# k, v and the queries of pairs 0 and 1 projected from one row of x and weights for each k tile

## The diff under test

The order of transfers at the start, the storage for them and the order of the first projections change:

- x and the weights of k, q of pair 0, v and q of pair 1 are laid side by side in memory. For each of the 8 k tiles a partition reads one row of 3,648 bytes (for k tile 0 in two parts: x with k and q of pair 0, then v and q of pair 1). Before, x came in rows of its own, in six transfers, and q of pair 1 was a unit by itself.
- TensorE computes four projections for each k tile instead of three. It starts with the products of high parts, which wait for the high copies alone, and takes the low parts behind them. The last two k tiles are taken projection by projection.
- In the loop whole queries two pairs ahead are projected, and not two halves.
- The matmuls on constants at the start go from 16 to 9. The weight space of the first rows serves as four of seven raw buffers afterwards (six before). VectorE takes the low part of q of pair 2 from GpSimd.

```diff
 LATE = 4
-FIRST = ("k", "q0", "v")
-ORDER = ([("e", t) for t in range(KT // 2)] + [("q", j) for j in range(1, PAIRS)] + [("p", 0)]
+FIRST = ("k", "q0", "v", "q1")
+ORDER = ([("e", t) for t in range(KT // 2)] + [("q", j) for j in range(2, PAIRS)] + [("p", 0)]
          + [("o", n) for n in range(KT)] + [("p", 1)] + [("g", k) for k in range(KT)] + [("ug", 0), ("uu", 0)]
          + [u for f in range(1, NF - LATE + 1) for u in (("ug", f), ("uu", f), ("d", f - 1))]
          + [u for f in range(NF - LATE + 1, NF) for u in (("ug", f), ("uu", f))] + [("d", f) for f in range(NF - LATE, NF)])
 UNIT = {name: u for u, name in enumerate(ORDER)}
-EARLY = KT // 2 + 1
-X_PARTS = [(0, 1), (1, 2), (2, 4), (4, 6), (6, 7), (7, 8)]
-RAW = 6
+EARLY = KT // 2
+NX = 400
+W_PARTS = [(0, 0, 2 * P), (0, 2 * P, HALF)] + [(k, 0, HALF) for k in range(1, KT)]
+NPRE = NX + len(FIRST) * P
+RAW_OWN = 3
+RAW = RAW_OWN + EARLY
 SPLIT = 6
-WARM_START, WARM_LN1 = 16, 5
+WARM_START, WARM_LN1 = 9, 5
 ACTS = LATE
 SUMS_FROM = 6
...
-        raw = [new(f"raw{i}", [P, 1024]) for i in range(RAW)]
         split = [[new(f"w{i}{part}", [P, 1024], F32R) for part in ("h", "l")] for i in range(SPLIT)]
-        x_raw = new("x_raw", [P, KT, NK])
+        pre = new("pre", [P, KT, NPRE])
+        x_raw, w_pre = pre[:, :, NX - NK:NX], pre[:, :, NX:NPRE]
+        raw = [halves(new(f"raw{i}", [P, 1024])[:, :]) for i in range(RAW_OWN)] + [w_pre[:, 2 * t:2 * t + 2, :] for t in range(EARLY)]
...
+        def early_split(i, part):
+
+            k, first, end = W_PARTS[i]
+            return split[k // 2][part][:, k % 2 * HALF + first:k % 2 * HALF + end]
+
+        def early_raw(i):
+
+            k, first, end = W_PARTS[i]
+            return w_pre[:, k, first:end]
+
+        def parts_of(k):
+
+            return sum(tile <= k for tile, _, _ in W_PARTS)
+
+        def raw_of(u):
+
+            return raw[(u - EARLY) % RAW]
+
+        def landed(u):
+
+            return raw_in[(u - EARLY) % RAW], 16 * ((u - EARLY) // RAW + 1)
+
+        def q_after(j):
+
+            return j + 2 if j < PAIRS - 3 else PAIRS - 1 if j == PAIRS - 2 else None
 
...
             def load(u):
                 kind, i = ORDER[u]
-                if RAW <= u < RAW + EARLY:
-                    sp.wait_ge(early_lo, 2 * (u - RAW + 1))
-                elif u >= RAW:
+                if EARLY + RAW_OWN <= u < EARLY + RAW:
+                    sp.wait_ge(early_lo, parts_of(2 * (u - EARLY - RAW_OWN) + 1))
+                elif u >= EARLY + RAW:
                     sp.wait_ge(*low_done(u - RAW))
-                sp.dma_start(raw[u % RAW][:, :], weights[kind](i)).then_inc(raw_in[u % RAW], 16)
-
-            def load_early(u, first, end):
-                kind, n = ORDER[u]
-                s = slice(early_part(u, first).start, early_part(u, end - 1).stop)
-                sp.dma_start(raw[u][:, s], weights[kind](n)[:, s]).then_inc(early_in[u][first], 16)
-
-            def load_x(first, end):
-                sp.dma_start(x_raw[:, first:end, :], xT[:, first:end, :]).then_inc(x_in[first], 16)
-
-            for i in range(2):
-                load_x(*X_PARTS[i])
-                load_early(0, i, i + 1)
+                sp.dma_start(raw_of(u), halves(weights[kind](i))).then_inc(landed(u)[0], 16)
+
+            for i, (k, first, end) in enumerate(W_PARTS):
+                s = slice(NX + first if first else 0, NX + end)
+                sp.dma_start(pre[:, k, s], first_in[k][:, s]).then_inc(pre_in[i], 16)
+            load(EARLY)
             sp.dma_start(cols[:, C_G1:C_END], columns[:, C_G1:C_END]).then_inc(cols_in, 16)
             sp.dma_start(table[:, T_QS:T_END], tables[:, T_QS:T_END]).then_inc(scale_in, 16)
-            for t in (1, 2):
-                load_x(*X_PARTS[t + 1])
-                load_early(t, 0, 2)
-            load_early(3, 0, 2)
-            load_x(*X_PARTS[4])
-            load_x(*X_PARTS[5])
-            for i in range(2):
-                load_early(4, i, i + 1)
+            load(EARLY + 1)
             sp.dma_start(sink_b[:, :, :].rearrange("p a j -> p (a j)"), sinks[0, :].partition_broadcast(P)).then_inc(sinks_in, 16)
             sp.dma_start(hal[0:HR, :], halo_tables[:, :]).then_inc(hal_in, 16)
-            load(EARLY)
             sp.dma_start(table[:, 0:T_QS], tables[:, 0:T_QS]).then_inc(table_in, 16)
-            load(EARLY + 1)
+            load(EARLY + 2)
             sp.dma_start(p_raw[:, :, :], pT_in[:, :, :]).then_inc(p_in, 16)
-            load(EARLY + 2)
+            load(EARLY + 3)
             sp.dma_start(cols[:, 0:C_G1], columns[:, 0:C_G1]).then_inc(conv_in, 16)
-            for u in range(EARLY + 3, UNIT["o", 0]):
+            for u in range(EARLY + 4, UNIT["o", 0]):
                 load(u)
...
             def first_units():
 
-                outs = (bank[B_K][:, 0:NK], q_bank(0)[:, 0:NQ], bank[B_V][:, 0:NK])
-                for k in range(KT):
-                    w = split[k // 2]
-                    pe.wait_ge(early_lo, k + 1)
+                outs = (bank[B_K][:, 0:NK], q_bank(0)[:, 0:NQ], bank[B_V][:, 0:NK],
+                        q_bank(1)[:, 0:NQ])
+
+                def product(k, n, a, b, start=False, stop=False):
+                    m = (k % 2 * len(outs) + n) * P
+                    return pe.matmul(outs[n], split[k // 2][a][:, m:m + P], xs[b][:, k, NK - outs[n].shape[-1]:NK],
+                                     start=start, stop=stop, skip_group_check=True)
+
+                for i, (k, first, end) in enumerate(W_PARTS[:-2]):
+                    part = range(first // P, end // P)
+                    pe.wait_ge(x_hi, k + 1)
+                    pe.wait_ge(early_hi, i + 1)
+                    for n in part:
+                        product(k, n, 0, 0, start=k == 0)
                     pe.wait_ge(x_lo, k + 1)
-                    for n, o in enumerate(outs):
-                        m = (k % 2 * len(outs) + n) * P
-                        last = mm3(o, [w[i][:, m:m + P] for i in range(2)], [xs[i][:, k, NK - o.shape[-1]:NK] for i in range(2)],
-                                   k == 0, k == KT - 1)
-                        if n == len(outs) - 1 and k % 2 == 1:
-                            last.then_inc(w_used, 1)
-                        elif k == KT - 1:
-                            last.then_inc(early_ps, 1)
+                    for n in part:
+                        product(k, n, 0, 1)
+                    pe.wait_ge(early_lo, i + 1)
+                    for n in part:
+                        last = product(k, n, 1, 0)
+                    if k % 2 == 1:
+                        last.then_inc(w_used, 1)
+                for n in range(len(outs)):
+                    for k in (KT - 2, KT - 1):
+                        pe.wait_ge(x_lo, k + 1)
+                        pe.wait_ge(early_lo, parts_of(k))
+                        product(k, n, 0, 0)
+                        product(k, n, 0, 1)
+                        last = product(k, n, 1, 0, stop=k == KT - 1)
+                    last.then_inc(*((w_used, 1) if n == len(outs) - 1 else (early_ps, 1)))
 
             def tokens(x, first, n):
                 return [lambda k, i=i: x[i][:, k, first:first + n] for i in range(2)]
 
             def project_q(j, first, end):
 
-                if j == 1:
-                    pe.wait_ge(early_lo, 2 * EARLY - (end < KT))
-                elif first == 0:
+                if first == 0:
                     pe.wait_ge(q_lo, j - 1)
                     pe.wait_ge(*low_done(UNIT["q", j]))
...
             keep_warm(WARM_START)
             first_units()
-            project_q(1, 0, KT // 2)
 
             for j in range(PAIRS - 1):
                 scores(j)
-                if j == 0:
-                    turn_v()
-                project_q(j + 1, KT // 2, KT)
-                if j + 2 < PAIRS:
-                    project_q(j + 2, 0, KT // 2)
+                if j < PAIRS - 3:
+                    project_q(j + 2, 0, KT)
+                elif j == PAIRS - 3:
+                    project_q(PAIRS - 1, 0, KT // 2)
+                    embed(0, 0, 0)
                 else:
-                    for k in range(2):
-                        embed(0, 0, k)
+                    project_q(PAIRS - 1, KT // 2, KT)
+                    embed(0, 0, 1)
                 if j >= 1:
                     weigh_v(j - 1)
                     turn_rden(j - 1)
+                else:
+                    turn_v()
                 turn_prob(j)
 
...
-            def high_early(u, i):
-                sc.wait_ge(early_in[u][i if u in (0, EARLY - 1) else 0], 16)
-                s = early_part(u, i)
-                copy(split[u][0][:, s], raw[u][:, s]).then_inc(early_hi, 1)
+            def high_early(i):
+                sc.wait_ge(pre_in[i], 16)
+                copy(early_split(i, 0), early_raw(i)).then_inc(early_hi, 1)
 
 
             sc.wait_ge(ones_ok, 1)
             sc.activation(hesink[0:HR, :], ones[0:HR, 0:KV], ACT.Exp)
-            for k in range(KT):
```

(104 more changed lines are left out.)

## The program it belongs to

```python
def sliding_window_attention(x, w_qkv, b_qkv, sinks, w_o):   # H=16 heads, KVH=2, HD=64, BLOCK=WINDOW=128
    qkv = x @ w_qkv + b_qkv
    q, k, v = jnp.split(qkv, [H * HD, (H + KVH) * HD], axis=-1)
    ...                                       # each block of 128 queries sees its own and the previous 128 keys
    logits = scores * HD ** -0.5 - slopes * dist        # masked to 0 <= dist < 128
    m = jnp.maximum(jnp.max(logits, -1, keepdims=True), sink)
    pexp = jnp.exp(logits - m)
    probs = pexp / (jnp.sum(pexp, -1, keepdims=True) + jnp.exp(sink - m))
    return (probs @ v) @ w_o

def reference(x, p, ...):                     # DEPTH = 1, x (1, 2048, 1024), all float32
    x = layer_norm(ALPHA * x + sliding_window_attention(x, ...), ln1_g, ln1_b)
    ple = (p @ ple_w) * sigmoid(x @ ple_gate_w + ple_gate_b)
    h = causal_depthwise_conv(x @ ffn_w_up, conv_w, conv_b)      # 3 taps, 2 * 2816 channels
    g, u = jnp.split(h, 2, axis=-1)
    ffn = (gelu(g) * u) @ ffn_w_down
    return layer_norm(ALPHA * x + ffn + ple, ln2_g, ln2_b)
```

## Where the time went without the edit

| what | before |
|---|---|
| time, median of three (us) | 329.68 (328.74 to 342.57) |
| the profiled execution's own time (us) | 329.38 |
| its span on the slowest core, core 5 (us) | 327.6 |
| spans of the other cores (us) | 324.8 to 327.3 |
| TensorE busy (share of the span) | 314.9 us (96%) |
| VectorE / ScalarE / GpSimd busy | 66% / 56% / 59% |
| mean DMA rate over the span | 170 GB/s |

### Profiler output for the unedited kernel

How to read it: one execution, slowest core, us unless ns; L and a number is a source line. 1 busy time by engine, 2 the same in 40 slices (tenths; PEclk the granted TensorE clock), 3 DMA queues, 4 the chain that set the end, 5 groups by cost and what they waited for, 6 DMA issues and landing times.

```text
span 327.6 us, 5932 instructions; the slowest of 8 cores (324.8 to 327.6 us)
## 1 busy us (share of the span) xinstructions
PE 314.9 (96%) x2245; PEld 288.3 (88%) x2245; DVE 214.9 (66%) x398; ACT 182.0 (56%) x344; POOL 191.9 (59%) x100
## 2 busy tenths in 40 slices
PE   8699999999999999999999999999999999999991
PEld 8698888867999788999999999999999999999981
DVE  2546666765996655457665597688679668644465
ACT  4447887788530733895555555555555555556400
POOL 1005535413963341999997777776666666698800
PEclk9789999999999999999999999999999999999998
DMA  7996931212839068656666555555555555582003
GB/s 176 288 328 188 270 120 64 72 58 68 255 131 283 37 123 327 190 173 180 207 181 196 199 182 173 192 174 175 189 178 184 195 192 195 192 249 74 0 2 128
DMA packets 17196, 55.57 MB, mean 170 GB/s; under 512 B 2304, under 2 KB 3472, under 8 KB 17168
## 3 DMA queue, kind: packets, MB, share of 16 engines
q1 hardware_dynamic: 17168, 55.19, 52.9%
HBM read 54.13 MB, written 1.05 MB: 168 GB/s over the span
## 4 chain that ended last, share of the span: by engine, by line
PE 87%; ACT 4%; DVE 3%; DMA 2%; issue 1%; POOL 1%; SPq 1%; DVEq 1%; ACTq 0%
PE bank L324 27%; PE bank L325 26%; PE bank L326 26%; DMA raw<-w_first 2%; PE bank L381 2%; PE bank L403 2%; PE bank L419 2%; ACT prob L695 1%; POOL w5l L1190 1%; PE bank L538 1%; PE bank L502 1%; PE bank L427 1%; PE bank L519 1%; DVE prob L898 1%; DVEq L866 0%
## 5 line engine op out<-in xcount | busy, mean ns | idle before, releaser
L838 ACT ACTIVATE tap<-bank,cols 128x256 f32<-128x256 f32 x44 | 25.0, 568 | 67.2 <-PE bank L326 67.2
L1190 POOL TENSOR_TENSOR w5l<-raw,w5h 128x1024 fp32r<-128x1024 f32 x13 | 38.3, 2947 | 27.0 <-ACT w5h L674 26.9
L1125 DVE SCALAR_TENSOR_TENSOR tap<-bank,cols,tap 128x256 f32<-128x256 f32 x44 | 21.2, 483 | 43.9 <-ACT tap L838 43.4
L1190 POOL TENSOR_TENSOR w1l<-raw,w1h 128x1024 fp32r<-128x1024 f32 x13 | 33.2, 2556 | 25.5 <-ACT w1h L674 25.5
L1190 POOL TENSOR_TENSOR w4l<-raw,w4h 128x1024 fp32r<-128x1024 f32 x13 | 33.2, 2556 | 17.4 <-ACT w4h L674 17.3
L1190 POOL TENSOR_TENSOR w2l<-raw,w2h 128x1024 fp32r<-128x1024 f32 x14 | 41.0, 2929 | 4.1 <-ACT w2h L674 4.1
L326 PE MATMUL bank<-x1h,w5l 128*128 128x258 f32 x88 | 25.0, 284 | 0.0
L872 DVE TENSOR_TENSOR w0l<-raw,w0h 128x1024 fp32r<-128x1024 f32 x10 | 24.9, 2489 | 0.0
L324 PE MATMUL bank<-x1h,w5h 128*128 128x258 f32 x88 | 24.9, 282 | 0.0
L325 PE MATMUL bank<-x1l,w5h 128*128 128x258 f32 x88 | 24.8, 282 | 0.0
L1127 DVE SCALAR_TENSOR_TENSOR bank<-bank,cols,tap 128x256 f32<-128x256 f32 x44 | 21.7, 493 | 3.3
(11 more groups left out here) (337 smaller groups left out, 1093.7 us busy)
## 6 DMA issues: line engine op xcount, KB each, us to landing
raw<-w_up SPq DMA_DIRECT2D x44, 512.0 KB, 5.0
raw<-w_down SPq DMA_DIRECT2D x22, 512.0 KB, 4.4
raw<-w_o SPq DMA_DIRECT2D x8, 512.0 KB, 3.3
raw<-w_gate SPq DMA_DIRECT2D x8, 512.0 KB, 5.3
raw<-w_q SPq DMA_DIRECT2D x6, 512.0 KB, 9.9
raw<-w_first SPq DMA_DIRECT2D x3, 384.0 KB, 8.8
raw<-w_ple SPq DMA_DIRECT2D x2, 512.0 KB, 5.0
g_b<-ln_g SPq DMA_DIRECT2D x2, 512.0 KB, 7.5
```

Of the source, the lines that this page charges most:

```text
L838: sc.activation(tap[a][:, :], up_bank(kind, f)[:, HALO:NQ], ACT.Identity, scale=cols[:, c + 2:c + 3], bias=cols[:, c + 3:c + 4]).then_inc( ...
L1125: ve.scalar_tensor_tensor(tap[a][:, :], src[:, 1:1 + TOK], cols[:, c + 1:c + 2], tap[a][:, :], ALU.mult, ALU.add)
L1190: gp.tensor_tensor(w[1][:, :], raw[u % RAW][:, :], f32(w[0][:, :]), ALU.subtract).then_inc(w_lo_gp, 1)
```

## A guess before measuring

TensorE, busy 96% of the span, was taken as the bound, with only the start to win. A gain of 5.3 us less 1.1 us taken back gave 329.7 - 4.2 = 325.5 us, between 322.3 and 328.6 us.

## Measured

Run time went up by 4.4%.

| what | before | after |
|---|---|---|
| time, median of four executions each (us) | 329.21 | 342.94 |
| ratio, with its 95% interval | | 1.044 (1.039 to 1.049): slower |
| the profiled execution's own time (us) | 329.38 | 342.85 |
| its spans by core (us) | 324.8 to 327.6 | four cores 326.5 to 327.7, four cores 340.7 to 341.0 |

The ratio compares the means of three fast executions each, and leaves out the slow ones of 342.57 us (before) and 342.89 us (after). All four executions of the changed kernel lie between 342.85 and 344.41 us.

The account below looks back on a forecast made before the run.

Parts of the forecast that it names:

- stands between k tiles would be short: Start projections: x and weights of a k tile land together, so short waits and full clock on most cores.
- its other side: Start: a slowest core at half clock all projection phase loses up to 7 us; with late pair 2 weights, about 332 us.
- The gain at the start: Start to scores of pair 0: from an old start worth 26.7 us to near 21.4 us, a gain of 5.3 us.
- The last row of x and weights: Start transfers: the last of eight rows, 3.7 MB in all, lands near 16.2 us.
- the copies and subtractions: Start, behind the last row's landing: making high and low parts adds about 1.8 us.
- The rate of the transfers: Start: old rates hold, 1.44 MB in the first slice and 2.36 MB in the second.
- the old start: Kernel before: scores of pair 0 at 25.22 us plus 1.44 us for missing half of q of pair 1, 26.7 us.
- what the prediction took back for the logits and transposes: After the start: VectorE does q of pair 2's low part before pair 0's logits, perhaps delaying first transposes; 1.1 us.
- the end of the warming matmuls: Start: nine warming matmuls end near 4.2 us, before anything has landed; eight waits for transfers follow.
- the loop over the pairs keeps its pace: Loop behind the start: bound by TensorE with the same matmuls, so its pace and the gain stay to the end.

## Review

### Why the prediction was wrong

**The main cause.** A gain of 4 us was forecast, 325.5 us. The kernel took 342.9 us against 329.2 us, 4.4% slower, because in every one of its four executions two or four cores ran TensorE at a granted clock of 0.81 for about 160 us, in the profiled one from 13.9 to 173 us. At that clock a matmul of 258 columns starts every 0.133 us and not every 0.120 us, and these cores spanned 340.7 to 341.0 us where their neighbours took 326.5 to 327.7 us. The 14 us between the groups are the whole slowdown (13.7 us). The kernel before is no faster when it falls: of its 31 executions in the three comparisons with rare falls 5 fell, and three of these took 342.6 to 343.9 us, the other two 360.5 and 363.8 us. What the change altered is how often it falls.

The Trainium skill, page "TensorE: Matmul & The Clock Gate", section "Seeing it yourself", tells of a peak-current limiter that takes a die to 13/16 of the clock, 81.2%, under dense matmuls of several cores, and that operands all of zeros do not trip it. The 0.81 of the rows agrees with the first. With only the low parts of weights, x and attention output made zeros, and every instruction kept, no core fell in 10 executions, where with full low parts cores fell in 9 of 9 on another chip; that points the same way as the second. The Trainium skill also has the whole die at that clock, as long as the load lasts. The trace differs in both: in the profiled execution one pair of neighbouring cores of each die fell and the other did not, and the clock came back at 173 us while TensorE stayed busy. Other executions come nearer to it: in one of the kernel before all four cores of a die had a mean clock of 0.811 to 0.815, and it took 363.8 us.

**The step that failed.** The prediction held that stands between k tiles would be short and so most cores would keep the full clock, and looked on its other side only at half clock during the projections, 332 us. It took the clock for something that only idling loses. Here it was lost on cores with TensorE fully busy, at a third level, and for half of the kernel. The half clock was indeed mostly gone: of the eight cores only one dipped to 0.50 at the start, four before. That part was right and earned nothing.

**What in the change brings it** is narrowed and not settled. It is not the chip alone: with 16 warming matmuls again, as before the change, the changed kernel fell in 9 of 9 executions (345.3 us), and the kernel before in 2 of 14 on the same chip. So it is not their number either, and with 9 the kernel before stayed at 328.6 us, with a fall in 2 of 11. It is not a restart at full clock: with the first projection held back to 10.2 to 10.9 us, and half clock on four cores, it still fell in 6 of 6 (350.1 us). The order of products has a part or only happens to shift the cores: with the three products of each projection side by side again, as before the change, for six of the eight k tiles, it fell in 3 of 5. The new transfers and the whole queries in the loop were in every changed kernel that ran, so either may be what brings it. One reading is that cores at full clock come to the dense stretches together: with 16 warming matmuls all eight began the output projection within 0.5 us, each counted from its own first instruction, and six fell, the one looked at some 6 us into it; in the kernel before, half-clock dips had spread them over 3.2 us, and it fell in 5 of 31 executions. Bringing the cores of the kernel before closer, to 1.3 us by 28 warming matmuls, gave 2 of 4. Against it stands the kernel with the first projection held back: its cores began the output projection over 2.9 us, and it fell in 6 of 6. The direct test, cores set apart on purpose, came twice on chips on which even the kernel before always loses clock (351 and 353 us), so this reading is argued and not shown.

**The gain at the start was mis-sized, too.** The last row of x and weights was put at 16.2 us, the scores of pair 0 at 21.4 us, a gain of 5.3 us. On a core that kept its clock the row landed at 17.74 us and was usable at 19.68 us, as the copies and subtractions took 1.9 us, where about 1.8 us were reckoned; the scores began at 22.9 us. The rate of the transfers was right; the step that failed is that all of it would go to these rows. By 17.74 us the core had moved 4.2 MB (239 GB/s), and 0.5 MB of that was of transfers issued behind. And the old start was taken from the slowest core, 26.7 us with the missing half of q; on a core without the dip it was 22.35 + 1.44 = 23.8 us. So 0.9 us was won there. From the scores of pair 0 to those of pair 1, with the same work between them, it then took 29.71 - 22.89 = 6.82 us, and 28.09 - 22.35 = 5.74 us before: the wait for the low part of q of pair 2 (0.66 us) and one of 0.33 us in the first transposes of probabilities are in it. So the changed kernel is 0.2 us behind at the scores of pair 1: 29.71 us with all of q of pair 2 done, against 28.09 us with half of it missing, another 1.44 us. The 1.1 us between 6.82 and 5.74 are what the prediction took back for the logits and transposes, though part of them is a wait that it did not name. In the two executions with the old order of products in which no core fell, the kernel took 330 us, a ratio of 1.004 (1.002 to 1.006), and in the changed kernel itself the slowest of the cores that kept their clock spanned 327.3 to 328.1 us, 327.6 us before. So the change is worth about nothing even where the clock holds.

**A smaller miss** is the end of the warming matmuls. It was put near 4.2 us, before anything has landed. On one of the cores that kept their clock they ended at 5.2 us, the copy of the first row had begun at 4.4 us, and TensorE waited 0.18 us for it.

**What was right for the most part:** that the loop over the pairs keeps its pace at full clock. From one pair's scores to the next it took 6.24 us before and 6.27 us after (cores at full clock, pairs 3 and 4). Its end does not: from the scores of the last pair to the output projection it took 9.33 us before (66.24 to 75.57 us) and 10.07 us after (66.51 to 76.58 us), with new waits of 0.52 and 0.32 us on TensorE.

### What to carry to other kernels

When a change makes TensorE denser on all cores, look at the granted clock by core first, and allow for a slowdown that has nothing to do with any wait. A stand on the slowest core is worth only what it is worth against the second slowest kind of core, so read the gain off an undisturbed core as well. And reckon a transfer's arrival with a share of the rate gone to those issued behind it.

### What the runs showed of the hardware

- A granted clock of 0.81 under full load. In the first three comparisons and in the runs beside them it fell on pairs of neighbouring cores (0 and 1, 2 and 3, and so on) together, in the profiled executions 4 to 6 us into a dense stretch and for about 160 us; in four executions of 360 to 364 us some cores had a mean clock of 0.81 to 0.83.
- It costs less than the clock says: 258 columns every 0.133 us instead of 0.120 us, 11%, and 512 columns every 0.263 us instead of 0.233 us, 13%, where 1/0.81 would be 23%.
- It very likely depends on the data: no fall in 10 executions with zeros in the low parts, 9 of 9 with full ones on another chip.
- Chips differ. The kernel before took 328.5 to 329.2 us with rare falls in three comparisons, and 351.3 and 352.9 us with a fall in every execution in two others. There the changed kernel with the cores set apart had a first stretch of some 12 to 16 us at 0.81 near the start, on all eight cores of one chip and on six of the other.
